# An eighth weight buffer for the experts, and a shared end, in a one-layer trunk with a mixture of experts

**Profile.** One profiled execution on the slowest core, in us unless ns is written; L12 is line 12 of the kernel. 1 busy time (PEld: TensorE's weight loads), 2 busy tenths in 40 slices (PEclk: granted clock), 3 DMA queues, 4 the chain that ended last, 5 costly groups with the idle time before them and its releaser, 6 DMA issues.

```text
span 1548.0 us, 16341 instructions
## 1 busy us (share of the span) xinstructions
PE 1457.0 (94%) x7178; PEld 766.2 (49%) x7178; DVE 563.6 (36%) x752; ACT 172.2 (11%) x310; POOL 14.2 (1%) x22
## 2 busy tenths in 40 slices
PE   4988999999999999999999899899999999999994
PEld 4666887888655555434434334244343443442431
DVE  4776466977874133221211111221112122211113
ACT  3000332211100112001001001011010110100102
POOL 2000000000000000000000000000000000000000
PEclk9999999999999999999999999999999999999998
DMA  9999677879798489999999999999999999999992
GB/s 335 357 362 382 259 307 288 326 306 352 284 392 339 173 354 402 421 420 420 420 420 420 420 420 420 420 420 420 421 378 408 397 420 420 420 421 385 384 421 90
DMA packets 122807, 573.72 MB, mean 371 GB/s; under 512 B 8750, under 2 KB 43706, under 8 KB 68794
## 3 DMA queue, kind: packets, MB, share of 16 engines
q1 hardware_dynamic: 118168, 566.33, 91.4%
q10 hardware_dynamic: 4516, 5.50, 1.1%
HBM read 569.71 MB, written 2.10 MB: 369 GB/s over the span
## 4 chain that ended last, share of the span: by engine, by line
PE 69%; DMA 16%; DVE 7%; SPq 4%; ACT 2%; issue 1%; DVEq 0%; ACTq 0%
PE ps L1064 21%; PE ps L1095 14%; DMA mem<-in_moe_w_up 12%; PE ps L1013 8%; PE ps L768 7%; PE ps L989 6%; DVE mem L1221 3%; SPq L354 2%; PE ps L1033 2%; PE ps L1073 2%; PE ps L725 2%; DMA mem<-in_moe_w_gate 2%; DVE mem L1255 1%; DMA mem<-in_w_in 1%; DVE mem L1203 1%
## 5 line engine op out<-in xcount | busy, mean ns | idle before, releaser
L1064 PE MATMUL ps<-mem 128*64 128x512 f32 x2048 | 459.0, 597 | 24.8 <-DMA mem<-in_moe_w_up 19.8
L1064 PEld LDWEIGHTS ps<-mem 128*64 128x64 f32 x2048 | 142.1, 137 | 323.4 <-issue 322.1
L1203 DVE TENSOR_TENSOR mem<-mem,ps 128x1024 f32<-128x1024 f32 (+1 forms) x100 | 100.9, 1038 | 362.1 <-PE ps L1033 188.2
L1095 PE MATMUL ps<-mem 128*64 128x512 f32 x1024 | 226.3, 595 | 0.8 <-ACT mem L669 0.8
L768 PE MATMUL ps<-mem 128*128 128x256 f32 x896 | 196.5, 380 | 1.6 <-ACT mem L518 1.1
L1203 DVE TENSOR_TENSOR mem<-ps,mem 128x512 f32<-128x512 f32 (+6 forms) x89 | 57.3, 675 | 365.8 <-PE ps L1095 208.6
L768 PEld LDWEIGHTS ps<-mem 128*128 128x128 f32 x896 | 169.3, 190 | 26.0 <-ACT mem L518 1.3
L1221 DVE SCALAR_TENSOR_TENSOR mem<-mem 128x4096 f32<-128x4096 f32 x32 | 143.4, 4482 | 24.3 <-DMA mem<-in_w_mod 23.6
L1095 PEld LDWEIGHTS ps<-mem 128*64 128x64 f32 x1024 | 70.9, 137 | 143.2 <-issue 141.8
L1013 PEld LDWEIGHTS ps<-mem 128*128 128x128 f32 x1024 | 123.1, 196 | 15.8 <-issue 13.8
L1013 PE MATMUL ps<-mem 128*128 128x96 f32 x1024 | 128.6, 284 | 0.1
(11 more groups left out here) (254 smaller groups left out, 639.1 us busy)
## 6 DMA issues: line engine op xcount, KB each, us to landing
mem<-in_moe_w_gate SPq DMA_DIRECT2D x64, 2048.0 KB, 22.2
mem<-in_moe_w_up SPq DMA_DIRECT2D x64, 2048.0 KB, 20.2
mem<-in_moe_w_down SPq DMA_DIRECT2D x64, 2048.0 KB, 22.7
mem<-in_w_mod SPq DMA_DIRECT2D x32, 2048.0 KB, 9.2
mem<-in_w_mod SPq DMA_DIRECT2D x32, 1024.0 KB, 12.6
mem<-in_w_in SPq DMA_DIRECT2D x14, 2048.0 KB, 13.3
mem<-in_w_out SPq DMA_DIRECT2D x8, 2048.0 KB, 13.4
mem<-in_w_in SPq DMA_DIRECT2D x8, 1536.0 KB, 12.0
```

Of the source, the lines that this page charges most:

```text
L1064: ins = mm(bank(own(e) + m)[XH * hf:XH * hf + XH, :], xg[e % 2][:, kt, 0:XH], ws[m][:, kk, hf * 512:(hf + 1) * 512], start=(kt == 0), stop ...
L1095: ins = mm(bank(own(e) + 1 + q)[XH * h:XH * h + XH, :], hidT[:, f, 0:XH], w[:, f % 2, c0:c0 + 512], start=(f == 0), stop=(f == 7))
L1203: return V.tensor_tensor(o, a, b, op)
```

**Starting point.**

| what | us |
|---|---|
| time, median of 3 runs (lowest to highest) | 1550.65 (1548.95 to 1555.3) |
| the profiled execution, its own time | 1549.83 |
| the profiled execution, its span | 1548.0 |
| TensorE matmuls busy | 1457.0 (94% of the span) |
| VectorE busy | 563.6 (36%) |
| ScalarE busy | 172.2 (11%) |
| TensorE idle before L1064, waiting for a chunk of `moe_w_up` | 19.8 |

**Computes.**

```python
x = x + mod[:, 2] * mix                       # mixer output, gate 1
h = adaln(x, norm2_g, mod[:, 3], mod[:, 4])   # RMSNorm, scale, shift
x = x + mod[:, 5] * grouped_moe(h, ...)       # gate 2
return rmsnorm(x, final_g)

# grouped_moe, per expert, on the tokens routed to it:
hid = jax.nn.silu(xb @ w_gate[e]) * (xb @ w_up[e])
y   = hid @ w_down[e]                         # times the router's gate, added to its tokens

def rmsnorm(x, g):
    return x * rsqrt(mean(x * x) + eps) * g
```

**Patch.** The ring of the experts gets an eighth buffer, `ACC_A`, where the last sums of w_mod lay; its first chunk waits for `M_summed3`. What lay there moves: `gate2_h` to the end of the routing tables, `gate2_x` over masks no longer needed, and `fin_b` to the first ring buffer, fetched after the last expert instead of ahead of the first. A new tile `z` takes the second ring buffer. VectorE multiplies `xacc` by `fin_b` before the root is known; then ScalarE scales the first 128 tokens and VectorE the other 128. The first product of every combine waits for the first third of `y_ready` alone, and the reads of `n_over` on ScalarE and VectorE stand earlier. The semaphores of the group norms are merged, with counts (cut here).

```diff
-ESLOT = 7
+ESLOT = 8
...
-        gate2_h, gate2_x = at(ACC_A + D, 1024), at(ACC_A + D + 1024, 512)
-        eslot = [NSLOT_B * SLOT, (NSLOT_B + 1) * SLOT] + [i * SLOT for i in range(NSLOT_B)] + [ACC_B]
-        fin_b = at(ACC_A, D)
+        gate2_h = at(H1 + 3072, 1024)
+        eslot = [NSLOT_B * SLOT, (NSLOT_B + 1) * SLOT] + [i * SLOT for i in range(NSLOT_B)] + [ACC_B, ACC_A]
+        fin_b, z = at(eslot[0], D), at(eslot[1], NT, D)
...
         ident, ones = small(P), small(P)
+        gate2_x = at(cur[0], 512)
...
                 elif m == 6:
                     sp.wait_ge(ev("x1_ready"), 4)
+                elif m == 7:
+                    sp.wait_ge(ev("M_summed3"), 1)
                 elif m >= ESLOT:
                     sp.wait_ge(main["slot_used"], m - ESLOT + 1)
...
             for n in range(4):
-                t, half = divmod(n, 2)
-                sp.wait_ge(ev("out_ready"), n + 1)
+                half, t = divmod(n, 2)
+                sp.wait_ge(ev(f"out_ready{t}"), half + 1)
                 sp.dma_start(out[0, t * P:(t + 1) * P, half * 1024:(half + 1) * 1024],
-                             xacc[:, t, half * 1024:(half + 1) * 1024]).then_inc(ev("out_written"), 16)
+                             z[:, t, half * 1024:(half + 1) * 1024]).then_inc(ev("out_written"), 16)
...
-            act.wait_ge(ev("M_summed2"), 1)
-            act.dma_start(fin_b, final_g.partition_broadcast(P)).then_inc(ev("fin_in"), 16)
...
             for e in range(NE):
                 expert(main, e, NE)
-            final_squares(main, NE)
+            act.dma_start(fin_b, final_g.partition_broadcast(P)).then_inc(ev("fin_in"), 16)
             act.wait_ge(ev("over_tables_ready"), 1)
             n_over = act.value_load(itab[0:1, 0:1], min_val=0, max_val=NOVER)
+            final_squares(main, NE)
...
             nc.scalar.activation(rs3, ss, ACT.Sqrt, scale=1.0 / D, bias=eps).then_inc(ev("rms3"), 1)
+            act.wait_ge(ev("rs3_ready"), 1)
+            for h in range(2):
+                zh = z[:, 0, h * 1024:(h + 1) * 1024]
+                act.wait_ge(ev("z_ready"), 2 * h + 1)
+                nc.scalar.activation(zh, zh, ACT.Copy, scale=rs3[:, 0:1]).then_inc(ev("out_ready0"), 1)
...
                 def products(full):
+                    pe.wait_ge(L["y_ready"], 3 * e + 1 if p == 0 else 3 * e + 3)
                     for t in range(NT):
...
                 pe.wait_ge(L["added"], 4 * e)
+                combine(L, e, 0, other(e), many_e)
                 pe.wait_ge(L["y_ready"], 3 * e + 3)
-                combine(L, e, 0, other(e), many_e)
                 combine(L, e, 1, own(e), many_e)
...
                 multiply_y(L, n - 1)
+                n_over = None
+                if L is main:
+                    dve.wait_ge(ev("over_tables_ready"), 1)
+                    n_over = dve.value_load(itab[0:1, 0:1], min_val=0, max_val=NOVER)
                 add_combined(L, n - 1, 0, other(n - 1))
                 add_combined(L, n - 1, 1, own(n - 1))
+                dve.wait_ge(L["added"], 4 * n)
+                return n_over
...
+            dve.wait_ge(ev("fin_in"), 16)
+            for h in range(2):
+                half = slice(h * 1024, (h + 1) * 1024)
+                for t in range(NT):
+                    tt(z[:, t, half], xacc[:, t, half], fin_b[:, half], ALU.mult).then_inc(ev("z_ready"), 1)
             dve.wait_ge(ev("final_squared"), 1)
             V.reduce_sum(ss, ssf, AX).then_inc(ev("final_summed"), 1)
             dve.wait_ge(ev("rms3"), 1)
-            dve.wait_ge(ev("fin_in"), 16)
-            link(V.reciprocal(rs3, rs3))
-            for t in range(NT):
-                for h in range(2):
-                    half = slice(h * 1024, (h + 1) * 1024)
-                    V.scalar_tensor_tensor(xacc[:, t, half], xacc[:, t, half], rs3[:, t:t + 1], fin_b[:, half],
-                                           ALU.mult, ALU.mult).then_inc(ev("out_ready"), 1)
+            V.reciprocal(rs3, rs3).then_inc(ev("rs3_ready"), 1)
+            dve.wait_ge(ev("rs3_ready"), 1)
+            dve.wait_ge(ev("z_ready"), 4)
+            for h in range(2):
+                zh = z[:, 1, h * 1024:(h + 1) * 1024]
+                V.tensor_scalar(zh, zh, rs3[:, 1:2], None, ALU.mult).then_inc(ev("out_ready1"), 1)
```

More of the change, by code:

```diff
@@ L61 @@
 ]
+NORM_NO = {s[1]: i + 1 for i, s in enumerate(s for s in STEPS if s[0] == "N")}
 def expert_at(v):
@@ L189, in trunk @@
         gatex = route(NV, NT)
-        assert rt[0] <= H1 + 4096, rt[0] - H1
+        assert rt[0] <= H1 + 3072, rt[0] - H1
         HID = XG + 2 * KT * CAP
@@ L248, in trunk @@
         slot_full = [ev(f"slot_full{s}") for s in range(NSLOT)]
-        eslot_full = slot_full[NSLOT_B:NSLOT] + slot_full[0:NSLOT_B] + [ev("eslot_full")]
+        eslot_full = slot_full[NSLOT_B:NSLOT] + slot_full[0:NSLOT_B] + [ev("eslot_full"), ev("eslot_full_a")]
         mod_used, proj_used = ev("mod_used"), ev("proj_used")
@@ L270, in expert_fills @@
             return m // ESLOT + 1
-        TRUNK_FILLS = [transfers(NITEMS - 1, s) for s in (4, 5, 0, 1, 2, 3)] + [0]
+        TRUNK_FILLS = [transfers(NITEMS - 1, s) for s in (4, 5, 0, 1, 2, 3)] + [0, 0]
         MAIN_FILLS = [TRUNK_FILLS[s] + len(range(s, 12 * NE, ESLOT)) for s in range(ESLOT)]
@@ L392, in _ @@
                 if m == 0:
[L393 to L396, removed]
+                    sp.wait_ge(ev("N_scaled"), 4)
                 elif 2 <= m < 6:
@@ L407, in _ @@
             with sp.If(n_over > 0):
+                sp.wait_ge(ev("fin_in"), 16)
                 def first_element(at_v):
@@ L562, in _ @@
                 elif k == "N":
-                    act.wait_ge(ev(f"N_summed{n}"), 1)
+                    act.wait_ge(ev("N_summed"), NORM_NO[n])
                     nc.scalar.activation(rstd_b, bank(4)[:, 0:SEQ], ACT.Sqrt, scale=1.0 / GW, bias=eps)\
-                      .then_inc(ev(f"N_root{n}"), 1)
+                      .then_inc(ev("N_root"), 1)
                 elif k == "DT":
@@ L621, in _ @@
                 if s == ("N", 0):
-                    act.wait_ge(ev("N_scaled0"), 1)
+                    act.wait_ge(ev("N_scaled"), NORM_NO[0])
                     act.wait_ge(ev("B_scores"), 2)
@@ L839, in _ @@
                 elif k == "N":
-                    pe.wait_ge(ev(f"N_squares{n}"), 1)
+                    pe.wait_ge(ev("N_squares"), NORM_NO[n])
                     if n == 1:
-                        pe.wait_ge(ev("N_root0"), 1)
+                        pe.wait_ge(ev("N_root"), NORM_NO[0])
                     for j in range(4):
                         ins = mm(bank(4)[:, 0:SEQ], ones, squares[n][:, j, :], start=(j == 0), stop=(j == 3))
-                    ins.then_inc(ev(f"N_summed{n}"), 1)
+                    ins.then_inc(ev("N_summed"), 1)
                 elif k == "DT":
@@ L899, in _ @@
                     if n == 0:
-                        pe.wait_ge(ev("N_root2"), 1)
+                        pe.wait_ge(ev("N_root"), NORM_NO[2])
                     else:
@@ L927, in _ @@
                     if n == 0:
-                        pe.wait_ge(ev("N_root1"), 1)
+                        pe.wait_ge(ev("N_root"), NORM_NO[1])
                         pe.wait_ge(ev("B_out"), 2)
@@ L973, in _ @@
                     if half == 0:
-                        pe.wait_ge(ev("N_scaled3"), 1)
-                        pe.wait_ge(ev("N_scaled2"), 1)
+                        pe.wait_ge(ev("N_scaled"), NORM_NO[3])
+                        pe.wait_ge(ev("N_scaled"), NORM_NO[2])
                         if n == 1:
@@ L982, in _ @@
                     else:
-                        pe.wait_ge(ev("N_scaled1"), 1)
-                        pe.wait_ge(ev("N_scaled0"), 1)
+                        pe.wait_ge(ev("N_scaled"), NORM_NO[1])
+                        pe.wait_ge(ev("N_scaled"), NORM_NO[0])
                     w = arrived(pe, s).rearrange("p (k n) -> p k n", n=512)
@@ L1035, in products @@
                     if full:
+                        pe.wait_ge(L["y_ready"], 3 * e + 3)
                         for t in range(NT):
@@ L1267, in _ @@
                     dve.wait_ge(ev("B_out"), 2)
-                    tt(squares[1], yT[:, 4:8, :], yT[:, 4:8, :], ALU.mult).then_inc(ev("N_squares1"), 1)
+                    tt(squares[1], yT[:, 4:8, :], yT[:, 4:8, :], ALU.mult).then_inc(ev("N_squares"), 1)
                 if k in ("g", "wo") and s != ("g", 10, 1):
@@ L1291, in _ @@
                     link(tt(yT[:, 0:4, :], ac, ab, ALU.mult))
-                    tt(squares[0], yT[:, 0:4, :], yT[:, 0:4, :], ALU.mult).then_inc(ev("N_squares0"), 1)
+                    tt(squares[0], yT[:, 0:4, :], yT[:, 0:4, :], ALU.mult).then_inc(ev("N_squares"), 1)
                     at_item = where[s] + 1
@@ L1422, in _ @@
                     if n > 1:
-                        tt(squares[n], yg, yg, ALU.mult).then_inc(ev(f"N_squares{n}"), 1)
-                    dve.wait_ge(ev(f"N_root{n}"), 1)
```

(11 more changed lines are left out.)

**Estimate beforehand.** The weight stream was taken to bound the kernel until about 1095 us, TensorE from there to the end of the products. About 4.9 us there plus 1.5 us at the end made 6.4 us: forecast 1544.3 us, range 1541.0 to 1548.5.

**Effect.** Change in run time: -0.42%.

| what | before | after |
|---|---|---|
| time, median of 14 runs each, us | 1554.49 | 1548.09 |
| the profiled execution, its own time | 1549.83 | 1544.43 |
| the profiled execution, its span | 1548.0 | 1542.6 |
| TensorE idle before the gate and up products, waiting for a chunk of `moe_w_up` | 19.8 | 17.9 |

The ratio of the times is 0.9958 with a 95% interval of 0.9946 to 0.9971. Of 1554.49 us that is 6.5 us less, between 4.5 and 8.4 us. One run of after, 1577.84 us at a mean granted clock of 0.936 instead of 0.98, is left out of the ratio but stands in the median, which is 1547.71 us without it.

What follows compares the result with a forecast made beforehand.

Steps and rivals of the forecast that it cites:

- strongest way to the other side: Eighth chunk waits for `M_summed3`, first stalls not shortened, `fin_b` multiplies delay root by 1.5 us: about 1552 us.
- The limit of one chunk: Weight stream before 1095 us: gain capped at one chunk, 2 MB at 420 GB/s, 5.0 us; 5.5 held to 4.9.
- the holes in the stream: Experts' start: 0.9 us lost from 560 to 570 us, 1.6 from 610 to 615, perhaps half a microsecond beside them.
- the fetch of the norm's weight: Experts' weight stream: moving `fin_b` takes 1 MB, 2.5 us, out of it.
- The stalls behind 1095 us: After 1095 us the earlier start carries to the end unchanged; stream stalls there are worth nothing.
- The end: After the last product: earlier combine, early `n_over` read and shared scaling together give 1.5 us.
- the root come only 0.9 us sooner: At the end: multiplies by `fin_b` finish at about 1537.8 us on the old clock, so the root gains only 0.9 us.
- the first combine brought the adds forward: At the end: first combine starts after one of three multiplies, bringing the adds forward by 1.3 us.
- the stores would become the limit: Final scaling takes about 2.3 instead of 4.87 us; stores, 2 MB at 420 GB/s, need 5.0 us and then limit.

**Why the prediction was right, and where a step was off.**

The main cause of the 6.5 us is that the experts' weight stream no longer stands still early on: a chunk more fits ahead of TensorE, and 1 MB of other traffic is out of the way. TensorE waits for the stream until about 1095 us, so what the stream loses early, the kernel loses. Before, all seven buffers were full twice, about 568 and 610 us, while TensorE had not yet freed the next, and the rate below 421 GB/s in the windows around these points (362 over 10 us, 329 over 8 us) cost 3.15 us; 1 MB of the final norm's weight (2.5 us) passed in the same stretch. With both parts of the change the shortfall is 0.76 us, and the stretch from the first gather to the last products went from 950.2 and 950.6 us in two traces to 944.7 us. The prediction's strongest way to the other side, an eighth chunk held up by the sums of w_mod, did not happen: that chunk is issued at 558.28 us, 12.2 us before TensorE frees its first buffer.

**The limit of one chunk.** The prediction capped the gain of buffer and fetch together at one chunk, 2 MB at 420 GB/s or 5.0 us, and said 4.9 us. By the bytes that holds: the shortfall fell by 4.9 us. The measured gain was 5.5 to 5.9 us, so the term was 0.6 to 1.0 us too small. What the rest is stays open: up to the end of the last wait for a chunk the kernel before moved 0.3 MB more than the changed one beyond the norm's weight, so the chunk waited for was complete with less moved in all. No run isolated why.

**The two parts are not a sum.** The prediction added the holes in the stream (3.0 us) and the fetch of the norm's weight (2.5 us) and then cut the sum at the limit. With seven buffers and the fetch moved alone, the gain in this stretch was 1.35 us; with eight buffers and the fetch left in place, 3.5 us; with both, 5.7 us. So the buffer was worth 3.5 us with the fetch in place and 4.4 us with it moved, both under one chunk, and the moved fetch 1.35 us with seven buffers and 2.3 us with eight. Each part is worth more with the other one, as it should be where full buffers stop the stream, but only by 0.9 us, and two traces of the kernel before differ by 0.3 us. The fetch alone gave more than the 0.2 us that the holes account for, and that 1.2 us is as open as the rest above.

**The stalls behind 1095 us are worth nothing.** This held. Before, the rate is low in the 30th to 32nd and in the 37th and 38th of the 40 slices, counted from one. In the changed kernel too the stream falls, to 394 GB/s from 1140 to 1160 us and 384 GB/s from 1400 to 1420 us, and from the last wait for a chunk at 1091.58 us the start of the last products is as far away (415.99 us) as it was from 1095.16 us before (415.99 us).

**The end: right in direction, 1.5 us said, 1.83 us measured, and one step in it missed.** The prediction let the root come only 0.9 us sooner, because the multiplies by the norm's weight would hold it up. They do: they end at 1533.87 us, and the sum and the root follow at once. But the root came 1.7 us sooner, 12.42 us after the last product instead of 14.11. Two terms make up the difference. On the clock of the kernel before, the multiplies by the norm's weight ended at 1537.4 us and not at 1537.8, mainly because the first combine brought the adds forward by 1.55 us and not by 1.3: its product now starts 0.11 us behind the multiply that it waits for, where it started 0.41 us behind before. And the root started 0.1 us behind these multiplies, where the prediction's 0.9 us leaves about 0.5. The prediction doesn't name the table load that ScalarE makes ahead of the root. Before, the root waited for it:

```profile
1537.94 1.28 ACT L693 ACT_TABLE_LOAD   x1
1537.95 0.16 DVE L1671 TENSOR_REDUCE mem<-mem 128x2 f32<-128x8 f32 x1 [3.85 <-ACT mem L691]
1539.23 0.29 ACT L693 ACTIVATE mem<-mem 128x2 f32<-128x2 f32 x1
```

Now the load runs while VectorE still multiplies, from 1532.05 to 1533.33 us, and costs nothing. The Trainium skill, page "ScalarE: Activation LUTs", section "What ACT_TABLE_LOAD costs", states 1283 ns for the load, as the trace has it, and about 1380 ns of drain on top; in the kernel before the load starts 0.02 us after the operation ahead of it and the root 0.01 us after the load, so no such drain is seen and the measurement decides.

**What paid at the end.** The prediction said that the stores would become the limit once the scaling took 2.3 instead of 4.87 us. They were the limit already: from the first store to the end of the span it was 6.93 us in both kernels, and 6.94 to 6.98 us in the four other traces, whether the scalings took 4.87 or 2.19 us; the stores moved 404 to 406 GB/s from 1542 to 1546 us before and 403 GB/s from 1538 to 1540 us after. So the faster scaling was worth nothing beyond its first piece. With the old end put back and the early combine kept, the span ended 21.36 us after the last product, against 21.05 us in the changed kernel and 22.88 us before: the combine that waits for one third of `y` pays 1.5 us and the shared end 0.3 us. The shared end gives so little because the root comes only 0.1 us sooner than with the old end (12.42 against 12.54 us after the last product), and the first store then waits 1.15 us for ScalarE's half, little less than the 1.28 us of the first scaling before. VectorE's half is ready after 0.75 us; no run stored it first. The Trainium skill, page "VectorE: DVE Perf Modes", section "Mode 2×_2P — use both read ports for one tensor", says that an f32 operation in SBUF with one tensor source can run at twice the rate and one with two cannot. The trace agrees in direction, but not by the full factor: 0.75 us for 1024 elements a partition with a scalar alone, 1.22 us for the multiply with a second tensor, 1.6 times as long.

**The range.** The time of 1548.09 us lies near its upper end, 3.8 us above the forecast of 1544.3, and the gain was forecast to 0.1 us. That closeness is luck: the gain is known only to lie between 4.5 and 8.4 us, and in the traces both terms came out larger than forecast, 5.5 and 1.8 us instead of 4.9 and 1.5, together 7.4 us less the 1.97 us by which the experts began later. The time missed by more because of the base: the forecast started from three runs with a median of 1550.65 us, and 14 runs gave 1554.49. The first stage alone spreads by 7 us over the six traces.

**What to carry to other kernels.**

A buffer more in a ring was worth less than one chunk's transfer time here (3.5 and 4.4 of 5.0 us), and it can pay only if the stream stands still with all buffers full ahead of the last wait for data; look for holes in its rate there, and leave those behind it alone. Traffic taken out of a stream that stands still anyway mostly lengthens the standstill (1.35 of 2.5 us came through here), so add a buffer with it. At a kernel's end count from the first store: where the stores already run back to back, as here at 403 to 406 GB/s, only what brings the first one forward counts.

**What the runs showed of the hardware.**

In two of the six traces the clock of TensorE fell in the last products. Just before them TensorE pauses twice, for 1.42 and 0.83 us, in all six traces. The windows of the kernel with the old end show it:

```profile
1504.00:1506.00 2.00, 1.12 (x8) 0.74 (x8) 1.41 (x3) 0.78 (x2) 0.00 (x0) 1.00 0.01 4
1506.00:1508.00 2.00, 1.64 (x6) 0.65 (x8) 0.00 (x0) 0.00 (x0) 0.00 (x0) 0.68 1.02 369
1508.00:1510.00 2.00, 2.00 (x8) 0.53 (x6) 0.00 (x0) 0.00 (x0) 0.00 (x0) 0.50 0.44 168
1510.00:1512.00 2.00, 2.00 (x12) 0.61 (x10) 0.00 (x0) 0.00 (x0) 0.00 (x0) 0.97 0.00 0
```

The granted clock is 0.50, that is 1.2 instead of 2.4 GHz, from 1508 to 1510 us, and the 64 products take 15.68 us instead of 13.98:

```profile
1506.36 15.68 PE ps L1102 x64
```

In the kernel with seven buffers the granted clock was 0.57 to 0.58 from 1517 to 1521 us, right behind the second pause, and the products took the same 15.68 us.

The changed kernel has the same two pauses and kept 1.00 throughout in its trace. So 1.7 us at this place come and go from trace to trace, almost as much as the whole gain at the end (1.83 us). Why it falls in some and not in others is open.
